# 64 instead of 32 tokens take their u products from fetched rows

### What does this kernel compute?

```python
s_top, i_top = lax.top_k(scores, P_TOPK)          # 16 of 128 keys in each half of the query
...
cand_i = (i_top[:, :, 0, :, None] * N_KEYS + i_top[:, :, 1, None, :])...
best_s, best_pos = lax.top_k(cand_s, P_TOPK)
expert_idx = jnp.take_along_axis(cand_i, best_pos, axis=-1)
gates = jax.nn.softmax(best_s, axis=-1)
...
act = jax.nn.gelu(jnp.einsum("td,thkd->thk", hb, expert_u[eb]), approximate=False)
return jnp.einsum("thk,thkd->td", act * gb, expert_v[eb])
```

### What was edited?

The last 64 dense tokens, not 32, take their u products from fetched rows, so the dense u products have 320 columns, not 352, and the side entries are 32, not 16. The last token tile is routed first. The side entries come ahead of all main ones, and their steps and the rates of all entries are set anew. The gates' scratch has its axes swapped, so that a load of gates reads runs of 6 KB; it is still written in runs of 1 KB. Parts of the diff that only renumber waits and turns are left out.

```diff
@@ -1744,9 +1744,11 @@
 U_RING, R_STEPS, G_STEPS, G_TOK = 4, 12, 16, 8
 TD = T - P
 ND = TD // P
-SIDE = 32
+SIDE = 64
 SIDE_GROUPS, TU = P // SIDE, TD - SIDE
-ORDER = (0, 3, 1, 2)
+ORDER = (3, 0, 1, 2)
+FIRST_AT, SIDE_AT = ORDER.index(0), ORDER.index(NT - 1)
+TURNED = [q for q in range(NT) if ORDER[q] > 0]
 SLOTS = PH * TOPK
 ROWS = 4
 NEXP = NK
@@ -2023,10 +2025,10 @@
 FIRST_LOADS = N_HOT0 + N_HOT + 14
 
 
-SIDE_FROM = N_SEARCH + 2 * R_STEPS + 8
+SIDE_FROM = N_SEARCH + R_STEPS + 7
 N_TAIL0 = N_HOT0 + N_HOT
-ALONE = [N_SEARCH + R_STEPS + 7] + [N_SEARCH + R_STEPS * q + s for q in (2, 3) for s in (1, 2)]
-RATES = ((N_ROUTE, N_HOT0, 1, 1), (N_HOT0, N_TAIL0, 5, 6), (N_TAIL0, NEXP, 3, 4))
+ALONE = [N_SEARCH + R_STEPS + 7] + [N_SEARCH + R_STEPS * q + s for q in (2, 3) for s in (1, 2)] + [N_ROUTE + s for s in range(3)]
+RATES = ((N_HOT0, N_TAIL0, 3, 4), (N_TAIL0, NEXP, 3, 4))
 
 
 def slots_of_steps():
@@ -2054,7 +2056,7 @@
 
 
 IN_AT, OUT_AT, SIDE_ENTRIES, SIDE_LAST = slots_of_steps()
-SIDE_TURN = max(SIDE_LAST + 8, N_HOT0 + 2)
+SIDE_TURN = max(SIDE_LAST + 7, N_HOT0 + 2)
 assert SIDE_TURN + 1 < N_TAIL0 - SIDE // G_TOK
 SIDE_OF = {e: (2 * i, 2 * i + 1) for i, e in enumerate(SIDE_ENTRIES)}
 MAIN = [e for e in range(SLOTS + SIDE // 2) if e not in SIDE_OF]
@@ -2124,8 +2126,10 @@
         x = al.sb("x", [P, NT, D])
         v, vexp, v_in = ring.tile, A["expert_v"][0], ring.v_in
         a_in, g_in = [al.sem(f"a_in{i}") for i in range(RING)], [al.sem(f"g_in{i}") for i in range(2)]
+        g4_rows = [hot_all[:, 0:RING * TD], g4_odd[:]]
+        rows_of_g = lambda g: gmat[g].rearrange("j b x -> j (b x)")
         blocks_of_g = lambda ap: ap.rearrange("p (b x) -> p b x", x=G_RUN)
-        g4 = [blocks_of_g(hot_all[:, 0:RING * TD]), blocks_of_g(g4_odd[:])]
+        g4 = [blocks_of_g(x) for x in g4_rows]
         a = [hot_all[:, RING * TD + i * TU:RING * TD + (i + 1) * TU] for i in range(RING)]
         weights = lambda n: g4[n // RING % 2][:, :, n % RING * 64:(n % RING + 1) * 64]
         ss, ssum, ms, rstd = [al.sb(n, [P, 2 * ND if n == "ss" else ND]) for n in ("ss", "ssum", "ms", "rstd")]
@@ -2164,7 +2168,7 @@
 
                 rows, some = slice(piece * NK // 4, (piece + 1) * NK // 4), slice(piece * NK // 16, (piece + 1) * NK // 16)
                 sp.wait_ge(staged, 2 * (G_STEPS * gi + 8 * h + 8))
-                sp.dma_start(gmat[some, 2 * gi + h].rearrange("g j x -> j g x"),
+                sp.dma_start(gmat[some, :, 2 * gi + h, :].rearrange("g j x -> j g x"),
                              stage[h][:, rows, :].rearrange("p (g i) t -> p g (i t)", i=4)).then_inc(flushed[h], 16)
 
             def side_indices():
@@ -2183,9 +2187,9 @@
 
             for n in range(NEXP):
                 every(n)
-                if n == SIDE_FROM - 4:
+                if n == SIDE_FROM - 3:
                     side_indices()
-                if n == SIDE_LAST + 6:
+                if n == SIDE_LAST + 5:
                     side_activations()
                 if N_HOT0 <= n < N_HOT0 + N_HOT:
                     gates((n - N_HOT0) // G_STEPS, (n - N_HOT0) % G_STEPS)
@@ -2196,7 +2200,7 @@
                     sp.wait_ge(g_done, 2 * N_HOT)
                     for h in range(2):
                         sp.wait_ge(flushed[h], 64 * (N_HOT // G_STEPS))
-                    sp.dma_start(g4[0], gmat[group_at(0)].rearrange("b j x -> j b x")).then_inc(g_in[0], 16)
+                    sp.dma_start(g4_rows[0], rows_of_g(group_at(0))).then_inc(g_in[0], 16)
 
             for n in range(NEXP, NEXP + 4):
 
@@ -2407,8 +2411,9 @@
         @block.gpsimd
         def _(pool):
             halves = A["expert_rows"].rearrange("n (c d) -> (n c) d", c=2)
-            pool.wait_ge(got.idx_done, 1)
             for e in range(len(MAIN) + len(SIDE_ENTRIES)):
+                if e == MAIN[0]:
+                    pool.wait_ge(got.idx_done, 1)
                 if e == SIDE_ENTRIES[0]:
                     pool.wait_ge(got.side_at_in, 16 * SIDE_GROUPS)
                 got.fetch(pool, e, A["expert_rows"], halves)
@@ -2507,17 +2512,19 @@
                     dve.tensor_tensor(p4, p4, nums, ALU.mult).then_inc(picked, 1)
                 else:
                     c = s - 10
-                    if tt > 1 and c == 0:
+                    if tt - 1 in TURNED and c == 0:
                         copy_slots(tt - 1)
-                    if tt == 1:
+                    if tt == FIRST_AT + 1:
                         dve.wait_ge(got.idx_done, 1)
+                    if tt == SIDE_AT + 1:
+                        dve.wait_ge(got.side_idx_done, 2)
                     dve.wait_ge(picked, HALVES * tt + c + 1)
                     dve.tensor_reduce(flat(key[c]), pick[c], AX_X, ALU.add).then_inc(keys_done, 1)
-                    if tt == 0 and c == 1:
-                        dve.wait_ge(keys_done, 2)
+                    if tt == FIRST_AT and c == 1:
+                        dve.wait_ge(keys_done, 2 * tt + 2)
                         dve.scalar_tensor_tensor(out=got.idx[:], in0=flat(key[0]), scalar=float(NK), in1=flat(key[1]),
                                                  op0=ALU.mult, op1=ALU.add).then_inc(got.idx_done, 1)
-                    if tt == ORDER.index(NT - 1) and c == 1:
+                    if tt == SIDE_AT and c == 1:
                         dve.wait_ge(keys_done, 2 * tt + 2)
                         dve.tensor_scalar(flat(eg), flat(key[1]), 2.0, None, ALU.mult).then_inc(got.side_idx_done, 1)
                         dve.wait_ge(got.side_idx_done, 1)
@@ -2705,7 +2712,7 @@
     Alloc.sems = []
     x1 = nc.dram_tensor("x1_scratch", (T, D), F32, kind="Internal").ap()
     acts = nc.dram_tensor("act_scratch", (STORED * P, TU), F32, kind="Internal").ap()
-    gmat = nc.dram_tensor("gate_scratch", (NK // 4, TD // (8 * G_TOK), NK, G_RUN), F32, kind="Internal").ap()
+    gmat = nc.dram_tensor("gate_scratch", (NK // 4, NK, TD // (8 * G_TOK), G_RUN), F32, kind="Internal").ap()
     with Alloc(nc, "con") as al:
         con = Consts(al)
         hT = al.sb("h_hi", [P, KD, T], F32R), al.sb("h_lo", [P, KD, T], F32R)
```

More of the change, by code:

```diff
@@ L2102, in experts_block @@
         gate0, gate3 = [x[:].rearrange("p (h k) -> p h k", h=PH) for x in (got.gate, got.side_gate)]
-        gate_of = lambda q: {0: gate0, ORDER.index(NT - 1): gate3}.get(q, gate[q % 2])
+        gate_of = lambda q: {FIRST_AT: gate0, SIDE_AT: gate3}.get(q, gate[q % 2])
         flat = lambda ap: ap.rearrange("p h k -> p (h k)")
@@ L2208, in _ @@
                 sp.wait_ge(kept[i], 16 * STORED // 4)
-            sp.dma_start(g4[1], gmat[group_at(1)].rearrange("b j x -> j b x")).then_inc(g_in[1], 16)
+            sp.dma_start(g4_rows[1], rows_of_g(group_at(1))).then_inc(g_in[1], 16)
             for n in range(RING, NEXP):
@@ L2220, in _ @@
                     sp.wait_ge(wlo_done, n - 3)
-                    sp.dma_start(g4[k % 2], gmat[group_at(k)].rearrange("b j x -> j b x")).then_inc(g_in[k % 2], 16)
+                    sp.dma_start(g4_rows[k % 2], rows_of_g(group_at(k))).then_inc(g_in[k % 2], 16)
                 if n % 16 == 0 and n // 16 <= NT:
@@ L2252, in turn_slots @@
                 pe.wait_ge(chosen, STAGES * (tt + 1))
-                wait(pe, slots_done, tt - 1)
+                wait(pe, slots_done, TURNED.index(tt))
                 for i, src in enumerate((key[0], key[1], gate_of(tt))):
@@ L2277, in _ @@
                 every(n, n)
-                if n in (N_SEARCH + 2 * R_STEPS + 1, N_SEARCH + 3 * R_STEPS + 1):
+                if n in [N_SEARCH + (q + 1) * R_STEPS + 1 for q in TURNED[:-1]]:
                     turn_slots((n - N_SEARCH) // R_STEPS - 1)
@@ L2559, in copy_slots @@
             def copy_slots(tt):
-                dve.wait_ge(slots_t, tt)
+                dve.wait_ge(slots_t, TURNED.index(tt) + 1)
                 for i in range(3):
```

### What did one profiled run look like?

One profiled execution on the slowest core, in us unless ns is written; L12 is line 12 of the kernel. 1 busy time (PEld: TensorE's weight loads), 2 busy tenths in 40 slices (PEclk: granted clock), 3 DMA queues, 4 the chain that ended last, 5 costly groups with the idle time before them and its releaser, 6 DMA issues.

```text
span 1952.2 us, 28448 instructions
## 1 busy us (share of the span) xinstructions
PE 1899.0 (97%) x10366; PEld 1674.3 (86%) x10366; DVE 1483.0 (76%) x2883; ACT 827.0 (42%) x1718; POOL 518.0 (27%) x263
## 2 busy tenths in 40 slices
PE   7999999999999989999999999998999999999998
PEld 3789777888877888899999999998978888888886
DVE  3777545355466646788999999996799899899896
ACT  4110233100253253344445899994444444444443
POOL 0343201344201213100212422222243233334320
PEclk8999999999999999999999999999999999999999
DMA  7334410354211423257677899999999999999993
GB/s 282 87 108 173 150 44 22 129 206 139 86 44 61 160 70 108 76 174 251 236 247 246 294 379 382 370 377 388 372 361 400 401 401 392 388 402 401 386 384 119
DMA packets 213181, 473.30 MB, mean 242 GB/s; under 512 B 16056, under 2 KB 153456, under 8 KB 193872
## 3 DMA queue, kind: packets, MB, share of 16 engines
q1 hardware_dynamic: 189328, 320.89, 46.7%
q0 software_dynamic: 23040, 151.01, 19.7%
q10 hardware_dynamic: 704, 0.04, 0.0%
HBM read 421.92 MB, written 49.55 MB: 241 GB/s over the span
## 4 chain that ended last, share of the span: by engine, by line
PE 54%; DMA 1%; DVE 1%; issue 1%; ACT 0%; SPq 0%; DVEq 0%; POOLq 0%; POOL 0%; ACTq 0%
PE xin_out L2297 26%; PE xin_ps_u L2244 23%; PE xin_out L2272 4%; DMA con_raw<-in_expert_u 1%; DVE in_ulo L2430 0%; DVE experts_rows L1984 0%; DVE experts_acc L2011 0%; ACT in_uhi L2326 0%; DVE over_v_vlo L2601 0%; ACT over_v_vhi L2333 0%; DVE xin_wlo L2604 0%; DVE over_s_stage L2450 0%; DVE over_s_stage L2444 0%; SPq L2167 0%; DVE xin_x L2669 0%
## 5 line engine op out<-in xcount | busy, mean ns | idle before, releaser
L1966 POOL DMA_INDIRECT experts_rows<-in_expert_rows,experts_idx x128 | 252.3, 1971 | 623.3 <-DVE experts_acc L2011 504.1
L2244 PE MATMUL xin_ps_u<-con_h_hi,in_uhi 128*128 128x352 f32 x1024 | 336.9, 329 | 7.9 <-DVE in_ulo L2430 6.0
L2244 PE MATMUL xin_ps_u<-con_h_lo,in_uhi 128*128 128x352 f32 x1024 | 331.6, 324 | 0.0
L2244 PE MATMUL xin_ps_u<-con_h_hi,in_ulo 128*128 128x352 f32 x1024 | 331.3, 324 | 0.0
L2297 PE MATMUL xin_out<-over_v_vhi,xin_whi 128*128 128x512 f32 x768 | 239.4, 390 | 3.7 <-DVE xin_wlo L2604 3.7
L2297 PE MATMUL xin_out<-over_v_vlo,xin_whi 128*128 128x512 f32 x768 | 239.0, 390 | 0.0
L2297 PE MATMUL xin_out<-over_v_vhi,xin_wlo 128*128 128x512 f32 x768 | 238.8, 390 | 0.0
L2244 PEld LDWEIGHTS xin_ps_u<-con_h_hi,in_uhi 128*128 128x128 f32 x1024 | 193.6, 189 | 10.8 <-DVE in_ulo L2430 6.9
L2430 DVE TENSOR_TENSOR in_ulo<-con_raw,in_uhi 128x1024 fp32r<-128x1024 f32 x127 | 155.0, 1220 | 53.5 <-ACT in_uhi L2326 52.9
L2244 PEld LDWEIGHTS xin_ps_u<-con_h_lo,in_uhi 128*128 128x128 f32 x1024 | 193.7, 189 | 0.0
L2244 PEld LDWEIGHTS xin_ps_u<-con_h_hi,in_ulo 128*128 128x128 f32 x1024 | 193.6, 189 | 0.0
(11 more groups left out here) (468 smaller groups left out, 3858.1 us busy)
## 6 DMA issues: line engine op xcount, KB each, us to landing
con_raw<-in_expert_u SPq DMA_DIRECT2D x128, 512.0 KB, 6.0
con_raw<-in_expert_v SPq DMA_DIRECT2D x128, 512.0 KB, 10.7
con_raw<-in_w_in SPq DMA_DIRECT2D x36, 1024.0 KB, 6.1
act_scratch<-in_act SPq DMA_DIRECT2D x112, 176.0 KB, 4.1
experts_hot<-act_scratch SPq DMA_DIRECT2D x112, 176.0 KB, 11.7
gate_scratch<-in_stage SPq DMA_DIRECT2D x12, 1024.0 KB, 12.1
gate_scratch<-over_s_stage SPq DMA_DIRECT2D x12, 1024.0 KB, 12.9
experts_hot<-gate_scratch SPq DMA_DIRECT2D x16, 768.0 KB, 13.3
```

Of the source, the lines that this page charges most:

```text
L1966: pool.indirect_dma_start(out=self.rows[:, s, :], out_offset=None, in_=rows, in_offset=bass.IndirectOffsetOnAxis(ap=self.idx[:, r:r + 1], ...
L2244: mm = pe.matmul(ps_u[s % 2][:, 0:TU], a[s % 2][:, k, :], m[:, k, P:P + TU], start=(i == 0), stop=(i == 3 * KD - 1))
```

### How fast was the old version?

| | before |
|---|---|
| median time | 1946.95 us (1946.16 to 1951.3) |
| profiled execution | 1953.96 us, span 1952.2 us |
| TensorE busy | 1899.0 us, 97% |
| VectorE busy | 1483.0 us, 76% |
| ScalarE busy | 827.0 us, 42% |
| u stage (first to last product) | 826.1 to 1417.4 us |
| chain that ended last | TensorE 54%: the v products 26%, the u products 23%, the gates' products 4% |
| DMA | 473.30 MB, mean 242 GB/s; about 400 GB/s in the v stage |

### What was predicted before the run?

TensorE was taken to pace the u stage, with VectorE limiting the gain, and full DMA engines to bind the v stage. About 26 us gained less about 25 us lost gave 1946 us, within 1928 to 1965.

### Faster or slower?

About level: a run takes 0.50% more time than it did.

The kernel became slower: 1958.93 us median (1954.79 to 1959.92, 5 runs) against 1948.35 us (1946.16 to 1951.3, 5 runs), ratio 1.0050 with a 95% interval of 1.0035 to 1.0066. The profiled execution took 1959.66 us (before: 1953.96 us), its span is 1957.9 us (before: 1952.2 us). The two profiled spans are 5.7 us apart, the medians 10.6 us: the profiled execution before was slower than any of its timed ones, so about half of the median's difference cannot be placed in the traces.

The account below looks back on a forecast made before the run.

Parts of the forecast that it names:

- The u stage gains 26 us: Whole u stage: products cut to 320 columns save 40 us if nothing else binds, of which about 26 us come through.
- 13 us in the first 60 steps: First 60 steps of the u stage: 13 of 19 us come through, since VectorE's step is already 3.65 us.
- 1 us in the 20 last steps: Last 20 steps of the u stage: TensorE already idles at full DMA, so 1 of 6 us comes through.
- VectorE would take a part of the gain in the routing steps: Routing steps, u stage: VectorE needs 3.65 us of a 3.85 us step, while TensorE's step falls to 3.54 us.
- The gate steps gain because they give up four entries: 48 gate steps, u stage: VectorE nearly full, but four row entries of about 2.5 us each leave; 12 of 15 us gained.
- The v stage loses 25 us: v stage: 101 entries instead of 80 on full DMA engines, less three savings, lose about 25 us.
- 54 us for 21 entries: v stage: 21 more entries of 1.05 MB, at 2.46 us per MB of DMA time, cost 54 us.
- 14 us for the 6 KB runs: v stage: gates loaded in 6 KB runs, 25 MB at 2.46 instead of 3.1 us per MB, give back 14 us.
- 5 us for the smaller activations: v stage: smaller loads of activations give back 5 us.
- 10 us of slack: v stage: an unknown slack absorbs perhaps 10 us of the added DMA time.
- VectorE goes to about full in the v stage: v stage: VectorE's busy share rises from 92.7% to about full.
- DMA and VectorE, both full, stall each other: Way to a clear loss: short runs no dearer than long; v stage loses 38 us, kernel 1960 us; no chance given.

### Why was the prediction wrong?

The measured 1958.93 us lies in the range of 1928 to 1965, but the forecast was practically no change, 1946 us, and the kernel became 0.5% slower. The main cause: the v stage, which already moved 396 GB/s, was given 101 entries (each 128 fetched rows of 8 KB) instead of 80. At TensorE's pace it would need an estimated 430 GB/s with them, and no 100 us of these runs moved more than 413. With half the bytes of these entries left out, and all of VectorE's work still done, the v stage went from 559.5 us back to 527.1 us and the kernel took 1925.04 us. With all bytes kept and VectorE working on only 128 of the 1024 columns of these entries, the stage was still 553.5 us and the kernel took 1953.56 us.

- **The u stage gains 26 us: it gained 26.8 us.** The forecast was 13 us in the first 60 steps, 12 us in the gate steps (which build the gates) and 1 us in the 20 last steps. The traces show 10.5, 11.9 and 4.4 us. So the total is in part luck: one piece came out 2.5 us less and another 3.4 us more. That VectorE would take a part of the gain in the routing steps held: it is busy 49.0 of 50 us there, and TensorE pauses. Why the last steps, at full DMA, gained 4.4 us and not 1 was not tested.
- **The gate steps gain because they give up four entries: this step failed.** With the entries spread as before the change, four more of them in the gate steps and one more ahead of these, the gate steps took 254.0 us against 254.6 us. VectorE was busy 49.8 of 50 us, and that was just enough. So moving five entries to the v stage bought nothing in the u stage. It cost 16.1 us in the v stage: without this move the kernel took 1946.51 us instead of 1958.93 us. This part of the change alone turned a small gain (ratio to before 0.9981, 0.9968 to 0.9993) into the loss. The forecast never weighed the move by itself.
- **The v stage loses 25 us: it lost 32.3 us.** The sum was 54 us for 21 entries less 14 us for the 6 KB runs, 5 us for the smaller activations and 10 us of slack. The 14 us was the term that was mis-sized: with the runs of 1 KB put back alone the v stage grew by 5.4 us and the kernel by 7.6 us. With 5.4 us in its place the sum is 34 us, with 7.6 us it is 31 us. The 14 us had been worked out from the time of packets in a queue at a share above 1, where packets overlap. (The forecast's 3.1 us per MB for these loads comes out of its rows as 3.0, which is what gives 14 us over 25 MB; 3.1 would give 16.) The 5 and the 10 us were not tested one by one.
- **VectorE goes to about full in the v stage: it did not.** It was busy 362.8 of 400 us there, before the change 361.3 us; it did more entries and fewer steps.
- **DMA and VectorE, both full, stall each other: the named way to a loss.** Its kernel time of 1960 us is close to the measured one, but its mechanism is not what happened. Cutting VectorE's busy time from 363 to 229 of 400 us returned some 6.0 of 32.3 us; cutting bytes returned them all. And its premise, that short runs are no dearer than long ones, does not hold: with the 1 KB runs put back the kernel took 7.6 us more.
- **What stays open.** The profiled spans differ by 5.7 us, of which 5.5 us is the two stages (-26.8 and +32.3). The medians differ by 10.6 us, and no trace shows where the rest lies. Nor is it settled why five entries cost 16.1 us of the v stage and not the 13 us of their bytes (5 x 1.05 MB x 2.46 us per MB); the pauses of TensorE described below may be a part.

The Trainium skill, page "DMA: Bandwidth & Descriptors", section "Bandwidth" (Measured, and Where 436 GB/s comes from), gives about 425 GB/s for a 16 MB transfer of one core and 435 GB/s as the ceiling of the ports. The most that any 100 us of these traces moved is 413 GB/s, a little below both. The page's section "Why small descriptors are slow (HBM only)" puts a fixed cost of about 3 cycles on each packet, and counts one cycle for 32 bytes. For 25 MB of gates in packets of 1 KB and not 6 KB that makes an estimated 4.5 us (3/32 less 3/192 of 58 us at 435 GB/s); the trace's 5.4 us is near it.

### What carries over to other kernels?

Before work is moved between two stages, price the move by itself, at both ends, by what holds up each stage: here five entries of fetched rows were free in the stage they left, even at 99.6% of VectorE busy, and cost 16.1 us in the one they came to. Where an engine shows a wait in another engine's name and both that engine and the DMA engines look full, two runs settle it: the work without the bytes, and the bytes without the work. Durations of packets are a poor price for longer runs in a saturated stretch: here they said some 15 us for the stage, which measured 5.4 us (the kernel 7.6 us). And a stage may be sized ahead of time by the bytes that one of its steps needs at TensorE's pace, set against the most GB/s that the traces have shown.

### What did the runs show of the hardware?

- **Neither a DMA share of 1.0 nor the GB/s by themselves are a sign of a limit.** The kernel before showed 1.03 at 396 GB/s over 400 us of the v stage, with TensorE never waiting; with its gates read in runs of 6 KB it showed 1.01 at the same 396 GB/s, while ScalarE's wait for v went from 47.5 to 5.8 us, and moved 410 GB/s over 100 us without a pause of TensorE. With half rows the share was still 0.93 at 326 GB/s. The median time from issue to landing of a load of activations does not decide it either: it was 11.7 us in the kernel before (176 KB a load), where TensorE never waited, and 11.8 us in the changed one (160 KB), where it did. It was 15.2 us with VectorE's work cut and 5.3 us with half rows.
- **One pause of TensorE cost more than its length.** VectorE waited 5.36 us for a load of activations, and TensorE then 4.00 us for VectorE. After this pause the granted clock of the next 5 us was 0.70 of full speed, a mix of the 2.4 and 1.2 GHz levels. The wait of VectorE, and the timeline of TensorE in the changed kernel (start us, us, each row two products):

```profile
1615.52 0.49 DVE L2604 TENSOR_TENSOR xin_g<-xin_g,experts_hot 128x320 f32<-128x320 f32 x1 [5.36 <-DMA experts_hot<-act_scratch]
```

```profile
1613.14 0.61 PE L2301 MATMUL xin_out<-over_v_vhi,xin_wlo 128*128 128x512 f32 x2
1617.76 1.19 PE L2301 MATMUL xin_out<-over_v_vhi,xin_whi 128*128 128x512 f32 x2 [4.00 <-DVE xin_wlo L2611]
1618.75 1.05 PE L2301 MATMUL xin_out<-over_v_vlo,xin_whi 128*128 128x512 f32 x2
1619.61 1.05 PE L2301 MATMUL xin_out<-over_v_vhi,xin_wlo 128*128 128x512 f32 x2
1620.46 0.86 PE L2301 MATMUL xin_out<-over_v_vhi,xin_whi 128*128 128x512 f32 x2
1621.16 0.63 PE L2301 MATMUL xin_out<-over_v_vlo,xin_whi 128*128 128x512 f32 x2
```

  The 5 us after it (us; busy us and instructions of TensorE, its weight loads, VectorE, ScalarE and GpSimd; granted clock, DMA share, GB/s):

```profile
1618.00:1623.00 5.00, 5.00 (x16) 3.95 (x17) 5.00 (x7) 1.87 (x4) 1.67 (x1) 0.70 1.04 405
```

  The first four pairs after the pause take 3.4 us from start to start where they would take 1.8 us, so this pause of 4.0 us cost some 1.6 us more. From 1500 to 1900 us the changed kernel started 1641 products and not 1766; 17.7 us of the missing 28.3 us are pauses, and the other 10.6 us are products that came slower than one every 226 ns. How much of these 10.6 us is the clock was not worked out: the granted clock was 1.00, 0.97, 1.00 and 0.98 in the four stretches of 100 us.
